# Gate and up projections by Strassen's scheme: seven half-size products for 16 feature tiles of the first feed-forward block

**Profiler page.** How to read it: one execution, slowest core, us unless ns; L and a number is a source line. 1 busy time by engine, 2 the same in 40 slices (tenths; PEclk the granted TensorE clock), 3 DMA queues, 4 the chain that set the end, 5 groups by cost and what they waited for, 6 DMA issues and landing times.

```text
span 843.0 us, 9743 instructions; the slowest of 8 cores (839.1 to 843.0 us)
## 1 busy us (share of the span) xinstructions
PE 803.7 (95%) x3649; PEld 651.1 (77%) x3649; DVE 561.6 (67%) x725; ACT 469.5 (56%) x647; POOL 7.9 (1%) x23
## 2 busy tenths in 40 slices
PE   6999999999999999999999798999899998879995
PEld 5888888888888888898888686888788887656663
DVE  5574444444443222259498678999889998688997
ACT  6453233222223222345645658888888888778685
POOL 0000000000000000010000001000000000000000
PEclk9999999999999999999999989999999999989999
DMA  7523223323323233323637959999999999999991
GB/s 206 175 78 106 94 99 100 100 100 100 101 87 119 89 94 112 101 75 103 195 130 229 316 164 344 327 343 321 348 314 345 320 343 322 343 325 340 331 325 50
DMA packets 50799, 170.95 MB, mean 203 GB/s; under 512 B 5432, under 2 KB 8760, under 8 KB 50752
## 3 DMA queue, kind: packets, MB, share of 16 engines
q1 hardware_dynamic: 50752, 170.33, 61.8%
HBM read 170.05 MB, written 0.26 MB: 202 GB/s over the span
## 4 chain that ended last, share of the span: by engine, by line
PE 81%; DVE 9%; ACT 4%; DMA 3%; issue 2%; SPq 0%; DVEq 0%; ACTq 0%
PE ps L1650 73%; PE ps L1656 3%; DMA raw<-stream 3%; DVE w_lo L1109 2%; PE ps L1975 2%; ACT w_hi L682 1%; PE ps L1798 1%; PE ps L1993 1%; DVE xt L1459 1%; DVE tail_lo L1109 1%; DVE tb L1274 1%; PE ps L1787 1%; DMA raw<-gate_up 1%; ACT fold L967 0%; DVE ta L1274 0%
## 5 line engine op out<-in xcount | busy, mean ns | idle before, releaser
L1109 DVE TENSOR_TENSOR w_lo<-raw,w_hi 128x1024 fp32r<-128x1024 f32 (+1 forms) x114 | 135.0, 1204 | 78.4 <-ACT w_hi L682 77.6
L1650 PE MATMUL ps<-x_hi,w_hi 128*128 128x512 f32 x392 | 154.0, 393 | 7.7 <-DVE x_lo L1136 7.6
L682 ACT ACTIVATE w_hi<-raw 128x1024 fp32r<-128x1024 f32 (+1 forms) x114 | 115.6, 1037 | 74.2 <-PE ps L1650 60.7
L1650 PE MATMUL ps<-x_lo,w_hi 128*128 128x512 f32 x392 | 153.5, 392 | 0.0
L1650 PE MATMUL ps<-x_hi,w_lo 128*128 128x512 f32 x392 | 153.5, 392 | 0.0
L1650 PEld LDWEIGHTS ps<-x_hi,w_hi 128*128 128x128 f32 x392 | 74.3, 189 | 23.4 <-issue 8.1
L1650 PEld LDWEIGHTS ps<-x_lo,w_hi 128*128 128x128 f32 x392 | 74.1, 189 | 15.7
L1650 PEld LDWEIGHTS ps<-x_hi,w_lo 128*128 128x128 f32 x392 | 74.2, 189 | 15.2
L1650 PE MATMUL ps<-w_hi,xs_hi 128*128 128x512 f32 (+1 forms) x180 | 73.3, 407 | 3.9 <-DVE xs_lo L1499 2.3
L1650 PE MATMUL ps<-h_hi,w_hi 128*128 128x512 f32 (+1 forms) x198 | 72.5, 366 | 0.0
L1650 PE MATMUL ps<-h_hi,w_lo 128*128 128x512 f32 (+1 forms) x198 | 72.3, 365 | 0.0
(11 more groups left out here) (284 smaller groups left out, 1471.8 us busy)
## 6 DMA issues: line engine op xcount, KB each, us to landing
raw<-stream SPq DMA_DIRECT2D x69, 512.0 KB, 11.3
deep_mix<-stream SPq DMA_DIRECT2D x54, 512.0 KB, 18.1
raw<-gate_up SPq DMA_DIRECT2D x41, 512.0 KB, 4.1
deep_x<-stream SPq DMA_DIRECT2D x36, 512.0 KB, 14.9
deep_x_hi<-stream SPq DMA_DIRECT2D x36, 512.0 KB, 16.9
deep_x_lo<-stream SPq DMA_DIRECT2D x36, 512.0 KB, 16.9
spare<-stream SPq DMA_DIRECT2D x18, 512.0 KB, 15.3
raw<-down SPq DMA_DIRECT2D x16, 512.0 KB, 3.8
```

Of the source, the lines that this page charges most:

```text
L682: act.activation(hi[:, at, cols], src[:, cols], ACT.Copy).then_inc(hi_split, 1)
L1109: dve.tensor_tensor(lo[:, at, cols], src[:, cols], hi[:, at, cols].bitcast(F32), ALU.subtract).then_inc(lo_split, 1)
L1650: ins = pe.matmul(dst, lhs, rhs, start=start and n == 0, stop=stop and n == 2)
```

**Old kernel.**

| what | value |
|---|---|
| time, three runs | 843.58, 877.1 and 895.77 us, median 877.1 |
| the profiled execution's own time | 844.68 us |
| its span, slowest core | 843.0 us (all cores 839.1 to 843.0) |
| granted TensorE clock, cores | 0.985 to 0.991 |
| TensorE busy with matmuls | 803.7 us (95%) |
| TensorE busy with weight loads | 651.1 us (77%) |
| VectorE busy | 561.6 us (67%) |
| ScalarE busy | 469.5 us (56%) |
| GpSimd busy | 7.9 us (1%), 23 instructions |
| TensorE's share of the chain that ended last | 81% |

**Reference program.**

```python
D_MODEL, SEQ, D_FF, DEPTH = 1024, 512, 2816, 2

def rmsnorm(x, g):
    x32 = x.astype(jnp.float32)
    y = x32 * lax.rsqrt(jnp.mean(x32 * x32, axis=-1, keepdims=True) + EPS)
    return (y * g.astype(jnp.float32)).astype(x.dtype)

def swiglu(h, w_gate, w_up, w_down):
    return (jax.nn.silu(h @ w_gate) * (h @ w_up)) @ w_down

for i in range(DEPTH):                 # layer 0 mixes by mLSTM, layer 1 by a sliding window
    f1 = swiglu(rmsnorm(x, g[0]), ffn_w_gate[i, 0], ffn_w_up[i, 0], ffn_w_down[i, 0])
    x = x + 0.5 * rmsnorm(f1, g[1])
    x = x + rmsnorm(mixer(rmsnorm(x, g[2])), g[3])
    f2 = swiglu(rmsnorm(x, g[4]), ffn_w_gate[i, 1], ffn_w_up[i, 1], ffn_w_down[i, 1])
    x = x + 0.5 * rmsnorm(f2, g[5])
```

**Change tried.** 16 of the 22 feature tiles are computed in 8 pairs; for each pair, gate and up make two matrices, 16 in all (`MATS`). For each matrix the weights are seen as 2 x 2 blocks (two feature tiles, two halves of the 1024 inputs) and the input as 2 x 2 blocks (two halves of the inputs, two halves of the tokens). Winograd's form of Strassen's scheme needs 7 products of half size in place of 8. One product is 4 x 3 matmuls of 128x128 by 256 tokens. GpSimd makes four sums of operand blocks once for each of four pairs of input tiles, and four sums of weight blocks for each matrix, in three instructions. VectorE combines the seven products in seven additions of 128x256. The operand must be fully normalised, so VectorE scales the input by gain and `rs` into `xn` first. Tiles 0 to 5 (`CLASSIC`) are computed as before, without the split of the hidden values right behind them; the hidden values stay in `h_raw` and are split at the end of the products. The splits of weights for the products work on 128x512 in a ring of 8 slots, issued 6 slots ahead of the product (`LEAD`). The first down tile takes the hidden tiles in another order (`H_ORDER`). The diff, cut to its core:

```diff
+CLASSIC = 6
+PAIRS = ((12, 13), (14, 15), (16, 17), (18, 19), (20, 21), (8, 9), (10, 11), (6, 7))
+MATS = 2 * len(PAIRS)
+PRODUCTS = 7
+LEAD = 6
+OPERAND = (0, 1, 2, 3, 5, 6, 4)
+ACCUM = (0, 1, 2, 3, 0, 2, 3)
...
 # GpSimd
+            def add_operands(k):
+                pool.wait_ge(xn_made, 2 * (k + 1))
...
+                pool.tensor_tensor(s1, a21, a22, ALU.add).then_inc(pool_made, 1)
+                pool.tensor_tensor(s3, a11, a21, ALU.subtract).then_inc(pool_made, 1)
...
+                pool.tensor_tensor(s2, s1, a11, ALU.subtract).then_inc(pool_made, 1)
...
+                pool.tensor_tensor(s4, a12, s2, ALU.subtract).then_inc(pool_made, 1)
+            def add_weights(q):
...
+                pool.tensor_tensor(made[:, T1:T3 + 1, :], raw[:, ub, :].rearrange("p (a c) -> p a c", c=HK * P),
+                                   raw[:, ua:ub + 1, 0:HK * P], ALU.subtract).then_inc(pool_made, 1)
...
+                pool.tensor_tensor(made[:, T2, :], raw[:, ub, HK * P:], made[:, T1, :], ALU.subtract).then_inc(pool_made, 1)
...
+                pool.tensor_tensor(made[:, T4, :], raw[:, ua, HK * P:], made[:, T2, :], ALU.subtract).then_inc(pool_made, 1)
+            for k in range(HK):
+                add_operands(k)
+            for q in range(MATS):
+                add_weights(q)
...
 # VectorE (ScalarE has the matching operands_hi, slot_split_hi, keep_first_product, pair_gate, hidden_hi)
+            def normalise(k):
...
+                for n, tile in enumerate((k, k + HK)):
+                    g = gain_col(0, 0, tile)
+                    dve.scalar_tensor_tensor(out=xn[:, k % 2, n, :], in0=x[:, tile, :], scalar=consts[:, g:g + 1],
+                                             in1=rs[:, :], op0=ALU.mult, op1=ALU.mult).then_inc(xn_made, 1)
+            def slot_split_lo(s):
...
+                ins = dve.tensor_tensor(w_lo[:, at, cols], product_source(q, j), w_hi[:, at, cols].bitcast(F32),
+                                        ALU.subtract)
...
+            def add_product(q, j, before, dst):
...
+                dve.tensor_tensor(dst, accum(q, j), before, ALU.add).then_inc(sums_made, 1)
+            def multiply(q, n):
...
+                dve.tensor_tensor(tile, tile, gated[:, n, :], ALU.mult).then_inc(h_made, 1)
+            def after_product(q, j):
...
+                p1, u2, e, f = (sums[:, n, :] for n in range(4))
...
+                if j == 1:
...
+                    add_product(q, 1, p1, u2)
+                if j == 2:
...
+                    add_product(q, 2, u2, e)
+                if j == 3:
+                    add_product(q, 3, u2, f)
...
+                    add_product(q, 3, e, out(1, 1))
+                if j == 4:
+                    add_product(q, 4, p1, out(0, 0))
+                if j == 5:
+                    add_product(q, 5, e, out(0, 1))
+                if j == 6:
...
+                    add_product(q, 6, f, out(1, 0))
...
 # VectorE's program
+                normalise(0)
+                hidden(0)
+                hidden(1)
+                operands_lo(0)
+                normalise(1)
+                hidden(2)
+                split_lo(8)
+                operands_lo(1)
...
+                hidden(4)
+                for s in range(LEAD):
+                    slot_split_lo(s)
+                hidden(5)
+                for s in range(SLOTS):
+                    if s:
+                        after_product(*divmod(s - 1, PRODUCTS))
+                    slot_split_lo(s + LEAD)
...
 # TensorE
+            def product(q, j):
...
+                if s == 0:
+                    pe.wait_ge(op_lo, KT + 3 * HK)
+                    pe.wait_ge(up_scaled, CLASSIC - 1)
...
+                if j >= 4:
+                    pe.wait_ge(sums_made, PRODUCTS * q + (1, 2, 4)[j - 4])
...
+                for k in range(HK):
+                    block = (ALL, at, slice(cols.start + k * P, cols.start + (k + 1) * P))
+                    ins = three(accum(q, j), (w_hi, w_lo), block, (oc_hi, oc_lo), (ALL, o, k), k == 0,
+                                k == HK - 1)
...
-                for c in range(4, FT):
+                for c in range(4, CLASSIC):
                     pe.wait_ge(up_scaled, c - 1)
                     for half in range(2):
-                        unit(2 * c + half, 2 * (c % 2) + half)
-                for d in range(KT - 1):
+                        unit(2 * c + half, 2 * (c % 2) + half, X0)
+                for q in range(MATS):
+                    for j in range(PRODUCTS):
+                        product(q, j)
+                first_down_tile()
+                for d in range(1, KT - 1):
                     down_tile(d)
```

More of the change, by code:

```diff
@@ L68, with used_count, units_to @@
 DOWN = (8, 8, 6)
+CLASSIC = 6
+PAIRS = ((12, 13), (14, 15), (16, 17), (18, 19), (20, 21), (8, 9), (10, 11), (6, 7))
+MATS = 2 * len(PAIRS)
+U0 = 2 * CLASSIC
+PRODUCTS = 7
+SLOTS = PRODUCTS * MATS
+SLOT_RING = 2 * RING
+LEAD = 6
+HK = KT // 2
+TH = T // 2
+OPERAND = (0, 1, 2, 3, 5, 6, 4)
+ACCUM = (0, 1, 2, 3, 0, 2, 3)
+T1, T3, T2, T4 = range(4)
+H_ORDER = (*range(12, 20), *range(0, 6), *range(8, 12), 20, 21, 6, 7)
+HIDDEN_IN = {-6: (0, 2), -5: (2, 3), -4: (3, 4), -3: (4, 5), -2: (5, 6), -1: (6, 8)}
+DOWN_IN = (-5, -3, -1)
+GATE_UP = list(range(U0)) + [2 * tile + m for pair in PAIRS for m in range(2) for tile in pair]
+def used_count(q, j):
+    return (PRODUCTS - 1) * q + j + 1
+def units_to(q):
+    return U0 + 2 * (q + 1)
 FFN1_UNITS = 2 * FT + len(DOWN) * KT
@@ L215, in build @@
         with ExitStack() as own:
+            oc_hi = sb("oc_hi", [P, PRODUCTS, HK, TH], F32R, own)
+            oc_lo = sb("oc_lo", [P, PRODUCTS, HK, TH], F32R, own)
+            with ExitStack() as use:
+                xn = sb("xn", [P, 2, 2, T], F32, use)
+                s_raw = sb("s_raw", [P, 2, 4, TH], F32, use)
+            t_raw = sb("t_raw", [P, 2, 4, HK * P], F32, own)
+            sums = sb("sums", [P, 4, TH], F32, own)
+            with ExitStack() as use:
+                use.enter_context(nc.sbuf_tensor("first_tiles", [P, CLASSIC, T], F32))
+                x0_hi = sb("x0_hi", [P, KT, T], F32R, use)
+                x0_lo = sb("x0_lo", [P, KT, T], F32R, use)
+            h_raw = sb("h_raw", [P, FT, T], F32, own)
+        with ExitStack() as own:
             x_hi = sb("x_hi", [P, KT, T], F32R, own)
@@ L384, in build @@
         hid_lo = sem("hid_lo")
+        xn_made = sem("xn_made")
+        sums_of_operands = 4 * HK
+        pool_made = sem("pool_made")
+        slot_hi = sem("slot_hi")
+        slot_lo = sem("slot_lo")
+        slot_used = sem("slot_used")
+        p1_kept = sem("p1_kept")
+        sums_made = sem("sums_made")
+        pair_silu = sem("pair_silu")
+        h_made = sem("h_made")
         half_down = sem("half_down")
@@ L487, in weights, with slot_at, product_source, accum @@
             return (w_hi, w_lo), (B_DEEP + at if u >= B_DEEP else u) % RING
+        def slot_at(s):
+            at = s % SLOT_RING
+            return at // 2, slice(at % 2 * HK * P, (at % 2 + 1) * HK * P)
+        def product_source(q, j):
+            ua, ub, made = (U0 + 2 * q) % RING, (U0 + 2 * q + 1) % RING, t_raw[:, q % 2, :, :]
+            first, second = slice(0, HK * P), slice(HK * P, UNIT)
+            return (raw[:, ua, first], made[:, T2, :], made[:, T3, :], made[:, T1, :], raw[:, ua, second],
+                    made[:, T4, :], raw[:, ub, second])[j]
+        def accum(q, j):
+            return ps[:, 4 * (q % 2) + ACCUM[j], 0:TH]
         def width_of(u):
@@ new lines, in slot_split_hi @@
+            def slot_split_hi(s):
+                if s >= SLOTS:
+                    return
+                q, j = divmod(s, PRODUCTS)
+                if j in (0, 4, 6):
+                    u = U0 + 2 * q + (1 if j == 6 else 0)
+                    act.wait_ge(raw_landed[u % RING], 16 * (u // RING))
+                else:
+                    act.wait_ge(pool_made, sums_of_operands + 3 * q + (0, 2, 1, 1, 0, 3)[j])
+                if s < SLOT_RING:
+                    act.wait_ge(unit_used, U0 - RING + s // 2 + 1)
+                else:
+                    q0, j0 = divmod(s - SLOT_RING, PRODUCTS)
+                    if j0 == PRODUCTS - 1:
+                        act.wait_ge(unit_used, units_to(q0))
+                    else:
+                        act.wait_ge(slot_used, used_count(q0, j0))
+                at, cols = slot_at(s)
+                ins = act.activation(w_hi[:, at, cols], product_source(q, j), ACT.Copy)
+                if j == PRODUCTS - 1:
+                    ins.then_inc(hi_split, 2)
+                else:
+                    ins.then_inc(slot_hi, 1)
@@ new lines, in keep_first_product, with pair_gate @@
+            def keep_first_product(q):
+                act.wait_ge(slot_used, used_count(q, 0))
+                if q:
+                    act.wait_ge(sums_made, PRODUCTS * (q - 1) + 5)
+                act.activation(sums[:, 0, :], accum(q, 0), ACT.Copy).then_inc(p1_kept, 1)
```

(186 more changed lines are left out.)

89 lines of the change are left out of this document (66 added, 23 removed).

**Effect.** The kernel now needs 2.0% more time.

The kernel became slower: 860.43 us (median of 8 runs) against 844.01 us (median of 10), a ratio of 1.0197 with a 95% interval of 1.018 to 1.0214. The ratio compares runs in which all cores had their usual clock; this leaves out, for the kernel before too, the longer runs that the table ahead of the prediction still holds.

What follows compares the result with a forecast made beforehand. The prediction took TensorE, busy for 20.00 of 20 us, to bound the kernel where the change acts. From 843.6 us, minus 13 gained, plus 18 given back (8, 8 and 2), it forecast 849 us, range 833 to 876 us.

Steps and rivals of the forecast that it cites:

- the scheme itself gains 13 us at most: TensorE's products: 768 matmuls of 512 columns cost 174 us, 1344 of 256 columns 161 us, gain at most 13 us.
- 2 us, for late hidden tiles: In front of the first down tile: late hidden tiles cost perhaps 2 us.
- the 8 us for VectorE's thin slack: Products: VectorE's 8.5 us in TensorE's 10.1 us, with in-order waits, loses half a microsecond per matrix, 8 us over 16.
- The strongest way to slower: Products: GpSimd's sums hold up VectorE for their whole length, 12.7 us per matrix, 882 us; slower by over 2%: 0.30.
- The 8 us of waiting ahead of the first product: Before the first product: some 35 us of VectorE work in 35 us, GpSimd in the chain; TensorE waits 8 us.

**Why the prediction came out 11 us low.**

**The main cause of the 16 us.** GpSimd's sums of weights stop VectorE while they read SBUF, and VectorE makes the splits and additions that TensorE waits for. The changed kernel took 860.43 us, 1.0197 of the kernel before. With these sums cut to a column, and the products reading raw blocks of the same size, it took 846.46 us (1.0016), and with the same sums computed on VectorE 847.55 us (1.0024); the stretch of the products fell from 177.3 us to 164.2 and 164.4 us. It needs GpSimd's reads: memsets in place of the sums, which kept GpSimd busy as long, 73.4 us of 140, cost nothing (847.37 us, 1.002). Nor did VectorE wait for what the sums deliver: between 100 and 240 us it waited 0.6 us in all, for TensorE. Without this hold the change gives nothing either, as a late start of the products eats the gain of the scheme.

The Trainium skill has the rule, in "SBUF — State Buffer", section "Who interferes with whom": a VectorE instruction with two SBUF inputs contends with a GpSimd instruction that reads SBUF, not with one that only writes it, and one with at most one SBUF input does not contend, outside the modes in which it takes both ports. The traces agree in all three points: 1.02 to 1.23 us in place of 0.68 us for the splits, 0.684 us beside memsets, 0.41 us for the additions from PSUM. The same page, in its section "SBUF: two separate sides", calls the shared port pair an exclusive lock that whoever starts first keeps for the whole instruction. The traces look like that: a split that began before a sum took its 0.68 us, and the held ones end 0.56 us behind the end of the sum, about the length of a free split.

**That the scheme itself gains 13 us at most was right.** The scheme replaces 768 matmuls of 512 columns, 174.1 us, by 1344 of 256 columns. Their distance of starts is 0.12 us and not half of 0.2267 us, so an eighth fewer columns gives 7% less time. Where nothing held TensorE it was busy for 140 of 140 us, and the whole stretch took 164.2 us against the 161.3 us of the count. Of the 2.9 us between them 2.6 us are a wait in front of the down projection, the same on every core with the hold and without it (from 265.49 us, the start of the last product's last matmul, to 268.20 us on the slowest core). It was put at 2 us, for late hidden tiles. The wait ends with a split of down weights, which stands behind splits of hidden tiles in VectorE's program. The other 0.3 us come from the choice of the two instants.

**The step that failed was the 8 us for VectorE's thin slack, with no term in the sum for GpSimd's hold.** The prediction read VectorE's load as 8.5 us for each of the 16 matrices, in the 10.1 us that TensorE needs for one, and charged half a microsecond for in-order waits. Two things were wrong in it. The durations of back-to-back instructions overlap: splits start 0.60 us apart and additions 0.33 us, so the load is 7 x 0.60 + 7 x 0.33 + 0.60 = 7.1 us, and in-order waits cost nothing: with the weight sums on VectorE, 2.35 us more for each matrix, TensorE still never waited between 100 and 240 us. And the term should have stood for GpSimd: its three sums take 2.48 + 1.62 + 1.66 = 5.8 us for each matrix. Between 100 and 240 us VectorE's 88 splits and 12 multiplications took 100.3 + 14.7 us in place of 100 x 0.68 us, 47 us too long, which over the 12.7 matrices of 11.0 us is 3.7 us each; 7.1 + 3.7 = 10.8 us is more than TensorE's 10.1 us. The cost is 13.1 us (177.3 less 164.2 us), not 8.

**The other side was named, with the right engine and a wrong size.** The strongest way to slower said that the sums hold VectorE for their whole length, with 882 us. The mechanism is the measured one. The prediction priced the sums by a memset, at 4.2 us for a matrix at most, where 5.8 us was measured; but additions from PSUM run beside the sums, so that 3.7 us of it hold, and the overlapping durations left VectorE more room than a load of 8.5 us does. The forecast gave slower by over 2% a chance of 0.30, with this mechanism as its strongest case, and left it out of its sum of 849 us, which came out 11 us low.

**The 8 us of waiting ahead of the first product were too few:** it came 12.4 us late. The prediction set some 35 us of VectorE's work against 35 us of room, but left out the place of the splits of units 10 and 11 behind a chain in which GpSimd makes four sums in turn, ScalarE rounds them and VectorE splits them, four times. TensorE waited 10.3 to 10.6 us at unit 10, the first unit of tile 5, by core, and then ran at 1.2 GHz until its clock rose, which cost another 2.1 us (median of the cores). With the operand sums cut to a column as well as the weight sums, the first product came 7.65 us earlier than with the weight sums alone cut, and the kernel took 840.69 us. Moving these splits ahead of the chain, alone, brought the first product from 90.25 to 78.7 us, and yet the down projection only from 267.55 to 265.05 us, as the hold by the weight sums took the time back, with a wait of 6.3 us at the third product and the low clock behind it. With these splits moved and the weight sums on VectorE the ratio was 0.9966 (0.9932 to 0.9999): about 3 us of the 13 us reached the end, by an interval that stops just short of no change.

The sum, by the medians of the cores: 12.4 us for the late first product, 13.1 us for the hold and 2.9 us in front of the down projection, less the 12.8 us that the count gains, is 15.6 us; the down projection began 15.65 us later. Against the prediction's 8, 8 and 2 us, the three costs of 12.4, 13.1 and 2.9 us are 10.4 us more, all in one direction, and that is nearly the whole miss; that 860.43 us still lies in the range of 833 to 876 us is owed to its width. How much of the 12.4 us another order could win back is open.

**What to carry to other kernels.**

Work moved to an idle GpSimd is not free when VectorE is near the critical path: ask of each VectorE instruction beside it whether it has two inputs in SBUF, and add to that engine's load up to the whole of GpSimd's time where it has (here 3.7 of 5.8 us for each matrix). Price a scheme with fewer multiplications by the distance of starts at its own tile width, and add what feeds it: splits, sums and the order in which a new stage's operands and the old stage's last splits stand in one in-order program. For an engine's load, use distances of starts, not durations, when instructions run back to back.

**What the runs showed of the hardware.**

- GpSimd's `tensor_tensor` instructions that read SBUF, 5.8 us for each matrix, held VectorE's instructions with two inputs in SBUF, to as much as 2.9 us for a split that takes 0.68 us alone. One that had begun before the GpSimd instruction took its 0.68 us. Memsets of 1.81 us each did not lengthen one of the 97 splits of their stretch (0.684 us on the mean).
- A float32r matmul of 256 columns starts 0.12 us behind the last one, 53% of the 0.2267 us of 512 columns; the weight loads then fill 140.00 of 140 us. The Trainium skill's "TensorE: Matmul & The Clock Gate", in the section "Wait — 56ns, not 53.3ns?", gives 215.7 ns for a back-to-back matmul of 512 columns when warm. The trace differs, with 0.2267 us for float32r at a granted clock of 1.00, and the measurement decides.
- In TensorE's wait of 10.6 us ahead of the products the granted clock fell from 1.00 to 0.50; it was 0.50 while the first matmuls ran, 0.88 on the mean of 82 to 84 us and 1.00 behind that. At 0.50 the matmuls of 512 columns start 0.43 us apart.
